# Attention's up products between the two scan directions, exponentials among the gate tiles, and the bias split moved from GpSimd to ScalarE and VectorE

**Profiler page.** The page is one execution under the profiler, slowest core; times in us unless marked ns, Lnnn a source line. Parts: engine busy times, 40 slices in busy tenths (PEclk is TensorE's granted clock), DMA queues, the critical chain, the costliest instruction groups (busy, mean ns, idle before and its releaser), DMA issues.

```text
span 2975.6 us, 42141 instructions
## 1 busy us (share of the span) xinstructions
PE 2707.9 (91%) x18127; PEld 1799.2 (60%) x18127; DVE 749.2 (25%) x1566; ACT 405.3 (14%) x799; POOL 38.0 (1%) x31
## 2 busy tenths in 40 slices
PE   9999999999999999997874848799999999999997
PEld 7777877677688777876764747534343434333343
DVE  1005300100162002344536460421111211121113
ACT  0002200100032002342122110100000100001001
POOL 1000000000000000000000030000000000000000
PEclk9999999999999999998997978799999999999999
DMA  8445344544444445422000014299979997999974
GB/s 295 163 151 188 128 155 155 192 147 155 151 175 156 148 149 197 170 100 99 3 3 2 3 59 156 115 416 414 410 283 405 412 413 311 375 412 412 410 277 205
DMA packets 88292, 637.30 MB, mean 214 GB/s; under 512 B 10264, under 2 KB 10264, under 8 KB 11504
## 3 DMA queue, kind: packets, MB, share of 16 engines
q1 hardware_dynamic: 86400, 628.62, 54.0%
q0 software_dynamic: 1744, 6.43, 0.9%
HBM read 632.38 MB, written 2.62 MB: 213 GB/s over the span
## 4 chain that ended last, share of the span: by engine, by line
PE 53%; issue 40%; DVE 4%; ACT 1%; POOL 1%; DMA 1%; DVEq 0%; POOLq 0%; SPq 0%
PE ps L603 21%; PE ps L614 10%; PE ps L810 5%; PE ps L701 3%; PE ps L761 2%; PE ps L985 1%; PE ps L950 1%; PE ps L982 1%; PE ps L974 1%; PE ps L673 1%; DVE arena L1891 1%; PE ps L581 1%; DVE arena L1870 1%; PE ps L846 0%; PE ps L1009 0%
## 5 line engine op out<-in xcount | busy, mean ns | idle before, releaser
L603 PE MATMUL ps<-X,ring 128*128 128x256 f32 x2816 | 617.4, 380 | 7.2 <-DMA ring<-weights 6.6
L603 PEld LDWEIGHTS ps<-X,ring 128*128 128x128 f32 x2816 | 535.9, 191 | 96.2 <-issue 25.3
L1145 PE MATMUL ps<-ring,arena 128*64 128x512 f32 (+1 forms) x1536 | 377.1, 598 | 0.0
L1145 PE MATMUL ps<-arena 128*64 128x512 f32 (+1 forms) x1536 | 371.3, 592 | 0.0
L614 PE MATMUL ps<-ring,arena 128*128 128x512 f32 x704 | 308.6, 592 | 0.0
L1145 PEld LDWEIGHTS ps<-ring,arena 128*64 128x64 f32 (+1 forms) x1536 | 127.8, 144 | 215.7 <-issue 210.6
L1145 PEld LDWEIGHTS ps<-arena 128*64 128x64 f32 (+1 forms) x1536 | 125.1, 142 | 219.3 <-issue 216.6
L1583 DVE TENSOR_TENSOR arena<-ps,arena 128x512 f32<-128x512 f32 x44 | 30.4, 691 | 820.1 <-PE ps L603 812.6
L614 PEld LDWEIGHTS ps<-ring,arena 128*128 128x128 f32 x704 | 133.8, 190 | 151.3 <-issue 149.3
L810 PE MATMUL ps<-arena,ring 128*128 128x256 f32 x784 | 172.5, 380 | 0.0
L810 PEld LDWEIGHTS ps<-arena,ring 128*128 128x128 f32 x784 | 147.8, 190 | 23.6 <-issue 4.1
(11 more groups left out here) (444 smaller groups left out, 2322.4 us busy)
## 6 DMA issues: line engine op xcount, KB each, us to landing
ring<-weights SPq DMA_DIRECT2D x402, 1024.0 KB, 6.8
arena<-weights SPq DMA_DIRECT2D x192, 1024.0 KB, 7.8
con<-consts SPq DMA_DIRECT2D x1, 1872.5 KB, 13.6
vec<-vectors SPq DMA_DIRECT2D x1, 1671.5 KB, 16.3
rel_scratch<-arena POOLq DMA_DIRECT2D x1, 1536.0 KB, 38.5
arena<-moe_bias POOLq DMA_DIRECT2D x1, 1152.0 KB, 12.1
X<-x_t SPq DMA_DIRECT2D x2, 512.0 KB, 5.5
ring<-weights SPq DMA_DIRECT2D x2, 512.0 KB, 6.5
```

The lines of the kernel that those rows point to most:

```text
L603: last = mm(dst[:, f, :], w[:, k, f * P:(f + 1) * P], X[:, k, :], start=(k == 0), stop=(k == KD - 1))
L1145: last = mm(put(half), stationary(4 * kq + k), SLOTS[j][:, k * 512:(k + 1) * 512], start=False, stop=(kq == 1 and k == 3))
```

**Old kernel.**

| what | before |
|---|---|
| time, median of 3 runs | 2973.95 us (2973.89 to 2975.93) |
| the profiled execution: its own time, its span | 2977.46 us, 2975.6 us |
| granted TensorE clock, mean | 0.97 |
| PE busy | 2707.9 us (91%) |
| DVE (VectorE) busy | 749.2 us (25%) |
| ACT (ScalarE) busy | 405.3 us (14%) |
| POOL (GpSimd) busy | 38.0 us (1%) |

**Computes.**

```python
def merge_branches(att, rwk, z_gate, p):
    g_att, g_rwkv = jnp.split(jax.nn.sigmoid(z_gate), 2, axis=-1)
    merged = g_att * (att @ p['w_up_att']) + g_rwkv * (rwk @ p['w_up_rwkv'])
    return merged @ p['w_out']

qc, kc, vc, fc, zc_gate = project(hc, p)
yc, sc_f, sc_b = bidir_scan(fc, zero_state, zero_state)
q, k, v, fx, zx_gate = project(hx, p)
att_x = window_attention(axial_rope(q), axial_rope(k), v, kc, vc, p['sinks'])
yx, _, _ = bidir_scan(fx, sc_f, sc_b)
mix_x = merge_branches(att_x, rwkv_output(yx, fx, p), zx_gate, p)
...
gu = x_b @ w_gu[e] + b_gu[e]
```

**Modification.** Three parts. The exponentials of the forward direction are issued by ScalarE among the gate tiles (`raised` after tile 28, `inverted` after tile 30) in place of after them; `Y` and `KS` change places, since `KS` is now written while the context's values are still to be read. The up products of the attention branch are done after the low-rank products of the backward direction, into banks 0 to 3, and VectorE multiplies them into the gates at two places (`gated`); the merge then adds `G` directly. The bias split leaves GpSimd: ScalarE does the copies after the last square root of the scan's normalisation, VectorE the two subtractions after `MG`.

```diff
--- before.py
+++ after.py
@@ -297,8 +297,8 @@
         U0, _ = area(7936, 4, CH)
         UU, _ = area(25748, 4, CH)
         STT, _ = area(26004, 4, CH)
-        Y = SH[:, 0:4, 0, :]
-        KS = SH[:, 8:12, 0, :]
+        Y = SH[:, 8:12, 0, :]
+        KS = SH[:, 0:4, 0, :]
         MG, _ = area(0, KD, T)
         MH, _ = area(2048, KD, T)
         EB0 = sb("EB", [P, 2, 4, CH])
@@ -390,6 +390,7 @@
         p2_done, p2_copied, at_done, at_copied = (sem(n) for n in ("p2_done", "p2_copied", "at_done", "at_copied"))
         lora_done, decay_ready, sig_ready, ll_ready, ex_a, ex_r = sem("lora_done"), sem("decay_ready"), sem("sig_ready"), sem("ll_ready"), sem("ex_a"), sem("ex_r")
         ex_inv, feat_ready = sem("ex_inv"), sem("feat_ready")
+        up_gated = sem("up_gated")
         m_done, mt_ready, bk_done, bk_ready = (sem(n) for n in ("m_done", "mt_ready", "bk_done", "bk_ready"))
         e_ready, w_done, w_ready, d_done, xz_ready = (sem(n) for n in ("e_ready", "w_done", "w_ready", "d_done", "xz_ready"))
         u0_done, u0_ready, uu_done, uu_ready = (sem(n) for n in ("u0_done", "u0_ready", "uu_done", "uu_ready"))
@@ -537,21 +538,6 @@
             pool.dma_start(HC[:, :, :], ctx_t).then_inc(ctx_loaded, 16)
             pool.wait_ge(st_ready, 18)
             pool.dma_start(BR[0:96, :], moe_bias).then_inc(bias_in, 16)
-            g = nc.gpsimd
-            pool.wait_ge(bias_in, 16)
-            g.tensor_copy(T3[0:96, :], BR[0:96, :]).then_inc(bias_cut, 1)
-            pool.wait_ge(bias_cut, 1)
-            g.tensor_copy(B3[0:32, :], T3[0:32, :]).then_inc(bias_cut, 1)
-            pool.wait_ge(bias_cut, 2)
-            g.tensor_tensor(BR[0:96, :], BR[0:96, :], T3[0:96, :], ALU.subtract).then_inc(bias_cut, 1)
-            pool.wait_ge(bias_cut, 3)
-            g.tensor_copy(T3[0:96, :], BR[0:96, :]).then_inc(bias_cut, 1)
-            pool.wait_ge(bias_cut, 4)
-            g.tensor_copy(B3[32:64, :], T3[32:64, :]).then_inc(bias_cut, 1)
-            pool.wait_ge(bias_cut, 5)
-            g.tensor_tensor(BR[0:96, :], BR[0:96, :], T3[0:96, :], ALU.subtract).then_inc(bias_cut, 1)
-            pool.wait_ge(bias_cut, 6)
-            g.tensor_copy(B3[64:96, :], BR[64:96, :]).then_inc(b3_ready, 1)
             pool.wait_ge(dve_step, DVE_STEP["y_final"])
             pool.dma_start(out, YT[:, :, :].rearrange("p n d -> p (n d)")).then_inc(out_stored, 16)
 
@@ -845,6 +831,17 @@
                     for t in range(4):
                         last = mm(ps[:, base + t, :], V(table, t * P, P)[two(d), :], SH[two(d), low, :, :].rearrange("p s t -> p (s t)"), start=True, stop=True)
                     last.then_inc(lora_done, 1)
+
+                def up(br, src):
+                    for b in range(2):
+                        blk = UP_AT + 2 * br + b
+                        loaded(blk)
+                        w = W(blk, 4)
+                        for dd in range(4):
+                            dt = 4 * b + dd
+                            for k in range(4):
+                                last = mm(ps[:, 4 * br + dt // 2, (dt % 2) * T:(dt % 2 + 1) * T], w[:, k, dd * P:(dd + 1) * P], src[:, k, :], start=(k == 0), stop=(k == 3))
+                        last.then_inc(block_used, 1)
 
                 def x_tiles(first, count):
                     for i in range(first, first + count):
@@ -936,7 +933,11 @@
                         pe.wait_ge(st_ready, 9)
                         lora(1, 0, 0)
                         lora(1, 1, 4)
+                        pe.wait_ge(sig_ready, 2)
+                        up(0, AT)
                     pe.wait_ge(feat_ready, d + 1)
+                    if d:
+                        pe.wait_ge(up_gated, 1)
                     for m in range(4):
                         Q = 4 * d + m
                         pair = order(d)[2 * m:2 * m + 2]
@@ -952,6 +953,8 @@
                             last.then_inc(m_done, 1)
                             if x:
                                 pe.wait_ge(bk_ready, 2 * Q + 1)
+                            elif Q == 4:
+                                pe.wait_ge(up_gated, 2)
                             for w, src in enumerate((BF, KF)):
                                 for p in range(4):
                                     for hp in range(2):
@@ -1036,16 +1039,7 @@
                 last.then_inc(pe_step, 1)
                 pe.wait_ge(dve_step, DVE_STEP["rw_ready"])
 
-                for br, src in enumerate((AT, YO)):
-                    for b in range(2):
-                        blk = UP_AT + 2 * br + b
-                        loaded(blk)
-                        w = W(blk, 4)
-                        for dd in range(4):
-                            dt = 4 * b + dd
-                            for k in range(4):
-                                last = mm(ps[:, 4 * br + dt // 2, (dt % 2) * T:(dt % 2 + 1) * T], w[:, k, dd * P:(dd + 1) * P], src[:, k, :], start=(k == 0), stop=(k == 3))
-                        last.then_inc(block_used, 1)
+                up(1, YO)
                 pe.wait_ge(dve_step, DVE_STEP["mg_ready"])
                 for b in range(OUT_BLOCKS):
                     loaded(OUT_AT + b)
@@ -1361,6 +1355,18 @@
                 def mixed(n):
                     act.wait_ge(at_done, n + 1)
                     A(AT[:, :, n * P:(n + 1) * P], ps[:, 7, :].rearrange("p (a b) -> p a b", a=4), ACT.Copy).then_inc(at_copied, 1)
+
+                def raised(d):
+                    act.wait_ge(ll_ready, d + 1)
+                    l8 = LL[:, :, :].rearrange("p t (c e) -> p (t c) e", e=CH)
+                    ar = AR[:, :, :, :, :].rearrange("p t c a e -> p (t c) a e")
+                    A(PC[:, :, :], TOT[:, :, :], ACT.Exp)
+                    A(ar[:, :, 0, :], ar[:, :, 0, :], ACT.Exp).then_inc(ex_a, 1)
+                    A(ar[:, :, 1, :], l8, ACT.Exp).then_inc(ex_r, 1)
+
+                def inverted(d):
+                    act.wait_ge(ex_r, d + 1)
+                    A(LL[:, :, :], LL[:, :, :], ACT.Exp, scale=-1.0).then_inc(ex_inv, 1)
 
                 act.wait_ge(xa_ready, 6 * LN_ACT)
                 act.wait_ge(xd_ready, 6 * LN_DVE)
@@ -1421,7 +1427,11 @@
                 for t in range(4):
                     last = A(BF[:, t, :], ps[:, t, :], ACT.Sigmoid, bias=V("a0", t))
                 last.then_inc(sig_ready, 1)
-                x_tiles(26, len(X_TILES) - 26)
+                x_tiles(26, 3)
+                raised(0)
+                x_tiles(29, 2)
+                inverted(0)
+                x_tiles(31, len(X_TILES) - 31)
                 act.wait_ge(pe_step, PE_STEP["vm_done"])
                 A(VM[:, :, :, :].rearrange("p (b c) d e -> p b (c d e)", b=4), ps[:, 4:8, :], ACT.Copy).then_inc(act_step, 1)
                 for d in range(2):
@@ -1431,14 +1441,9 @@
                             A(KF[:, t, :], ps[:, t, :], ACT.Sigmoid, bias=V("w0", 4 * d + t))
                             last = A(BF[:, t, :], ps[:, 4 + t, :], ACT.Sigmoid, bias=V("a0", 4 * d + t))
                         last.then_inc(sig_ready, 1)
-                    act.wait_ge(ll_ready, d + 1)
-                    l8 = LL[:, :, :].rearrange("p t (c e) -> p (t c) e", e=CH)
-                    ar = AR[:, :, :, :, :].rearrange("p t c a e -> p (t c) a e")
-                    A(PC[:, :, :], TOT[:, :, :], ACT.Exp)
-                    A(ar[:, :, 0, :], ar[:, :, 0, :], ACT.Exp).then_inc(ex_a, 1)
-                    A(ar[:, :, 1, :], l8, ACT.Exp).then_inc(ex_r, 1)
-                    act.wait_ge(ex_r, d + 1)
-                    A(LL[:, :, :], LL[:, :, :], ACT.Exp, scale=-1.0).then_inc(ex_inv, 1)
+                    if d:
+                        raised(d)
+                        inverted(d)
                     for m in range(4):
                         Q = 4 * d + m
                         for x in range(2):
@@ -1461,6 +1466,16 @@
                 A(YQ[:, :, :], YO[:, :, :], ACT.Square).then_inc(act_step, 1)
                 act.wait_ge(pe_step, PE_STEP["y_var"])
                 A(YQ[:, :, :].rearrange("p (b a) t -> p b (a t)", b=2), ps[:, 2:4, :], ACT.Sqrt, bias=EPS2[:, 2:3]).then_inc(act_step, 1)
+                act.wait_ge(bias_in, 16)
+                A(T3[0:96, :], BR[0:96, :], ACT.Copy).then_inc(bias_cut, 1)
+                act.wait_ge(bias_cut, 1)
+                A(B3[0:32, :], T3[0:32, :], ACT.Copy).then_inc(bias_cut, 1)
+                act.wait_ge(bias_cut, 3)
+                A(T3[0:96, :], BR[0:96, :], ACT.Copy).then_inc(bias_cut, 1)
+                act.wait_ge(bias_cut, 4)
+                A(B3[32:64, :], T3[32:64, :], ACT.Copy).then_inc(bias_cut, 1)
+                act.wait_ge(bias_cut, 6)
+                A(B3[64:96, :], BR[64:96, :], ACT.Copy).then_inc(b3_ready, 1)
                 act.wait_ge(block_used, OUT_AT + OUT_BLOCKS)
                 A(MH[:, :, :].rearrange("p (b a) t -> p b (a t)", a=2), ps[:, 0:4, :], ACT.Square).then_inc(act_step, 1)
                 act.wait_ge(pe_step, PE_STEP["mix_ms"])
@@ -1845,6 +1860,13 @@
```

(18 more changed lines are left out.)

**Forecast.** At three places a chain through ScalarE and VectorE was taken to bound the kernel while TensorE waits. Terms 18.8 + 16.5 + 17.9 = 53 us, less about 1 us of stalls, gave 2922 us, range 2912 to 2932.

**Effect.** New time over old: 0.9817, so faster.

| what | after |
|---|---|
| time, median of 4 runs | 2920.3 us (2917.66 to 2922.64) |
| before, beside it, median of 4 runs | 2974.19 us (2973.89 to 2975.93) |
| ratio, 95% interval | 0.9817 (0.98 to 0.9834) |
| the profiled execution: its own time, its span | 2917.66 us, 2915.6 us |
| granted TensorE clock, mean | 0.983 |

The kernel is 53.9 us faster by the medians. The runs of after fall in two pairs, 2917.66 and 2918.18 us at a mean granted clock of 0.983, 2922.43 and 2922.64 us at 0.980; the profiled one is of the first pair.

A forecast was written before the change was run, and what follows sets the result against it.

The forecast's parts named there:

- Exponentials: End of the gate tiles: exponentials and features done before the values' copy ends, first feature products near 1387.1; 18.8 us gone.
- forecast stall of the tiles: Gate tiles: with three banks, ScalarE's absence and its table loads should stall TensorE under 1 us.
- Up products: Between the directions: half of 30.75 us fits TensorE's idle, 15.4 us; VectorE's merge loses 2.29, 1.15 returns; net 16.5 us.
- Bias split: Normalisation: four scalings (17.63 us) and one product (2.52) would take about 1.15 each without GpSimd's split; 17.9 us gone.
- The loop of the experts moves whole: After the merge: expert loads wait for blocks used, so the experts' loop should move whole; no separate size given.
- The strongest way to slower: Up and output products: lower clock doubles some 46 us, later split holds loads back 10 us; 2978 us; slower 0.03.

The follow-up runs named there:

- the four experiments: Changed kernel, one thing altered each: bias split back on GpSimd 2938.97 us; split late on GpSimd 2921.64; up products back in merge 2937.17; forward exponentials back 2939.55.

**Why the prediction was right.**

The forecast was 2922 us (2912 to 2932) and the time is 2920.3 us. The kernel became 53.9 us faster because three stretches of the path to the end, in which TensorE waited or did work that fits elsewhere, became shorter, and nothing later took that back. Put back one at a time, the exponentials cost 17.9 us, the up products 15.5 and the bias split 17.3, against a kernel run beside them that has all three parts but does the split late on GpSimd (2921.64 us).

- **Exponentials: 18.8 us forecast, 18.4 in the trace.** The decays were ready some 30 us before ScalarE came to their exponentials, which stood behind the last gate tiles in its order, and TensorE then sat idle for 20.96 us. Among the tiles, the exponentials and VectorE's features are done 12 us before the last copy that the scan needs, and TensorE waits 1.98 us, for that copy. The forecast stall of the tiles, under 1 us, was 0.6 us.
- **Up products: 16.5 us forecast, 15.8 in the trace** (16.9 out of the merge, 1.13 back in the features). Attention's half of these products now runs while VectorE builds the backward features. The half left in the merge takes 16.03 us and not half of the former 30.75: behind 14.23 us of idle TensorE the granted clock is 0.50 over its first 3 us and 1.00 over its last 9. The half that moved also begins at 0.50 and takes 16.67 us, so this is paid twice, once off the path.
- **Bias split: 17.9 us forecast, 19.5 in the trace.** GpSimd did not delay the merge by its own 27 us of splitting; it held VectorE. The scalings fell from 17.63 to 1.38 us and two products from 2.52 and 2.44 to 1.23 and 1.22, 18.8 us together; the forecast had left out the second of these products and taken the scalings at 1.15 us. The other 0.7 us is TensorE's clock: the first 8 products of the normalisation took 1.99 us in place of 3.52, at a granted clock of 1.00 in place of 0.56. That the overlap was the cause is shown twice: with the split back on GpSimd in its old place the scalings took 17.64 us and the kernel 2938.97 us; with the split on GpSimd but after the merged product they took 1.38 us and the kernel 2921.64 us.
- **The loop of the experts moves whole**, as forecast: the first expert's product starts 60.9 us earlier in the trace and the end comes 60.0 us earlier. The expert loads that wait for the split had slack: with the split held back so that they start 10 us later the kernel took 2921.64 us.
- **The strongest way to slower did not come.** The way to a longer time that the forecast named was a lower clock over the up and output products, for some 46 us more; the granted clock over them is 0.88 and 0.94 after (0.91 and 0.91 before), between the two levels of 1.2 GHz (0.5) and 2.4 GHz (1.0).

What the sum left out is TensorE's clock. Behind 20.96 us of idle the first 32 products of the scan took 3.68 us, at a granted clock of 0.50; behind 1.98 us they take 1.96, at 1.00. The output products are 1.1 us shorter, and the stretch from the products right behind them to the first expert's product is 45.1 us in place of 50.5. With the 0.7 us above that is 9 us in the two traces, which the forecast had at nothing. Part of it comes and goes: the same stretch took 47.0 to 49.2 us in the four experiments, and one set of 16 products in it 5.14 us in the trace of after and 6.76 in two of them. So the 53.9 us between the medians, and not the 60.0 between the traces, is the measure of the change. How much of the clock's share the medians hold is not shown: the three mechanisms are shown by the experiments, but that the forecast's 2922 us came within 2 us of the median is in part luck.

The Trainium skill, on the page SBUF — State Buffer, section Who interferes with whom, says that VectorE shares a pair of SBUF ports with GpSimd as an exclusive lock, which operations with two SBUF inputs and scalings in a two-port mode need, and operations with one SBUF input outside those modes do not. The traces agree: beside GpSimd the SBUF products took 2.4 to 3.0 us and the scalings 2.88 to 6.15 us each, the product with one operand in PSUM 1.22 us as ever. That the scalings ran in such a mode no row says; they were held like the products.

**What to carry to other kernels.**

An operation that takes many times its usual duration in the rows is the first thing to price: the four scalings of 17.63 us pointed to a helper engine whose work "beside" the path held it up. Here holding that work back until VectorE was idle gave the same as moving it to other engines (2921.64 and 2920.3 us). Where inputs are ready long before an engine's order comes to them, move the work up and check only that the buffers ahead hold out for its length. Gains in separate stretches of one dependent path may be summed for a forecast; here the three added within a noise of about 5 us on each.

**What the runs showed that was not expected.**

The scalings were held one by one. Timeline of before, the first of them and the GpSimd operation beside it:

```profile
1759.74 6.84 POOL L546 TENSOR_TENSOR arena<-arena 96x3072 f32<-96x3072 f32 x1
1760.77 5.96 DVE L1922 TENSOR_SCALAR arena<-arena,vec 128x256 f32<-128x256 f32 x1
```

The four took 5.96, 2.88, 2.88 and 6.15 us, and each ended about 0.15 us behind one GpSimd operation, so that exactly one slipped in between two of them. A scaling that takes 0.35 us alone (1.38 us for four) thus cost about as long as what was left of the GpSimd operation beside it. GpSimd seems to pay too: its subtraction takes 6.01 us with VectorE idle and 6.84 us in the two traces where a VectorE product was running as it started. No run tested that by itself.
